# The low part of a weight unit is written over the raw unit: eight raw slots in place of four raw and four low ones

## The chip, the cores and the metric

The kernel runs on the eight cores of one Trainium2 chip, four cores on each of two dies. Each core has a tensor engine (TensorE, PE in the profile), a vector engine (VectorE, DVE), a scalar engine (ScalarE, ACT), GpSimd (POOL), and a queue engine that issues transfers (SyncE, SP). A core's sixteen DMA engines move data between the chip's memory (HBM) and the core's own memory. All eight cores run the same program on their own share of the tokens, and no core talks to another. The time of a run is that of the slowest core in device microseconds; where several runs are compared it is their median.

## The reference, cut to what matters

One decoder layer in fp32: a mixing part (pooling and a gated convolution), cross-attention over 256 memory rows, and a squared-ReLU MLP. Each core takes 64 of the 512 prompt tokens and 4 tokens of one sample, so nearly all the work is a few tokens times large weight matrices.

```python
h = rms(x, norm_mix);  proj = h @ w_in            # 2048 x 4096
x = x + concat(pool(u), conv(bg, cg, v)) @ w_out   # 2048 x 2048
k, v = rms(mem) @ w_k, rms(mem) @ w_v              # outputs, 256 rows
q = rms(x, norm_attn) @ w_q
x = x + attend(q, k, v) @ w_o
hm = rms(x, norm_mlp) @ w_up                       # 2048 x 8192
x = x + square(relu(hm)) @ w_down                  # 8192 x 2048
y = rms(x, norm_final)
```

## The kernel before

Weights go through the core as 242 units of 128 partitions x 2048 columns of fp32, 1 MB each, in the order of the stages: mix (32 units, numbers 0 to 31), out (16), k_slice (2), q (16, from 50), k (16, from 66), v (16, from 82), o (16, from 98), up (64) and down (64, from 178). The products are made with a format of reduced precision (fp32r), and to keep fp32's precision each unit is split into a high part and a low part: high is a cast of the raw unit, low is raw minus high. TensorE then multiplies high tokens by high weights, low tokens by high weights and high tokens by low weights; in k and v the tokens' two parts share one pass.

So each unit passes through four hands:

1. SyncE issues its load into a raw slot (line 457). The slots are taken in turn. There are four (`RING`), and from the o stage on four more (`more_raw`), which lie where attention data lay before. Before a slot is loaded again, SyncE waits until the low part of its former unit is written (line 452), since that is when the raw data have had their last reader. The first load into an extra slot waits for TensorE to have used the last unit that still needs that room.
2. ScalarE waits for the load and casts the unit in two halves into a high slot (`cut`, line 626). There are four high slots (`SPLIT`); from unit 4 on ScalarE first waits until TensorE has used the unit four before.
3. VectorE subtracts, half by half (`low`, line 666, called by its own `cut`), from the raw slot and the high slot into a low slot, of which there are four as well, in step with the high ones. It needs no wait of its own for the low slot, as the high slot's wait covers it.
4. TensorE multiplies (line 1000) and then counts the unit as used (`units_used`).

Each engine does its work in the order in which the program writes it, and so does SyncE's queue. Four other loads stand in SyncE's queue between those of the units: the memory rows (2 MB, ahead of unit 8), the pooling map (1 MB, ahead of unit 9), the cached keys (2 MB, ahead of unit 54) and the cached values (2 MB, ahead of unit 92). The cached values wait until TensorE has used the first block of the v stage, unit 85, because they lie where the turned memory rows were.

The rest of the layer is set among the units by tables of lags: after unit n, ScalarE and VectorE first cut later units and then do their share of a part. In the v stage such a part is `mem_mix`: TensorE makes 16 small products into a side bank (line 1136), ScalarE writes their high part (line 581), VectorE their low part (line 802), and TensorE's next 16 products into that bank wait for it. In the out stage the memory rows are turned by 32 transposes between the units, with two more operations of ScalarE and of VectorE after each unit.

Of the kernel before, what the change touches and what calls it, by code (L numbers as in the profile page):

```python
# [28 lines left out]
P = 128  # L29
# [25 lines left out]
RING = 4  # L55
# [220 lines left out]
def build(nc, weights, mem, w_pool, own, cache_k, cache_v, x_t, params, band, state_pool, state_conv,  # L276
          y_t, kv_out, pool_prompt, conv_prompt, pool_sample, conv_sample):
    ctx = ExitStack()
    with ctx:
# [7 lines left out]
        def at(name, shape, dtype, offset):  # L287
            return nc.alloc_sbuf_tensor_at(name, shape, dtype, offset=offset)
# [7 lines left out]
        RAW = new("raw", [P, RING, UNIT])  # L296
        HIGH = new("high", [P, SPLIT, UNIT], F32R)
        LOW = new("low", [P, SPLIT, UNIT], F32R)
# [42 lines left out]
        MORE_RAW = [at(f"more_raw_{pair}", [P, EXTRA, UNIT], F32, mix_at + pair * KT * 4 * OWN * 4) for pair in range(2)]  # L341
# [58 lines left out]

        def wait_filled(eng, *key):
            bank, n = FILL[key]
            eng.wait_ge(filled[bank], n + 1)
# [23 lines left out]
        with nc.Block() as block:  # L427

            @block.sync
            def _(sp):  # L430
# [3 lines left out]
                for n in range(SPLITS):  # L434
# [15 lines left out]
                    if before is not None:  # L450

                        sp.wait_ge(low_ready, HALVES * (before + 1))
                    elif slot >= RING:

                        sp.wait_ge(units_used, EXTRA_FROM[(slot - RING) // EXTRA][1] + 1)
# [30 lines left out]
            def _(act):  # L486
# [130 lines left out]
                def cut(n):  # L617

                    slot, count, _ = SLOTS[n]
                    act.wait_ge(raw_loaded[slot], 16 * count)  # L620
                    if n >= SPLIT:

                        act.wait_ge(units_used, n - SPLIT + 1)
                    for half in range(HALVES):
                        cols = slice(HALF * half, HALF * half + HALF)
                        act.activation(HIGH[:, n % SPLIT, cols], raw(n)[:, cols], ACT.Copy).then_inc(high_ready, 1)  # L626
# [23 lines left out]
            def _(dve):  # L650
# [17 lines left out]
                def cut(n):  # L668

                    for half in range(HALVES):  # L670
                        cols = slice(HALF * half, HALF * half + HALF)
                        dve.wait_ge(high_ready, HALVES * n + half + 1)
                        low(LOW[:, n % SPLIT, cols], raw(n)[:, cols], HIGH[:, n % SPLIT, cols]).then_inc(low_ready, 1)

# [201 lines left out]
            def _(pe):  # L876
# [50 lines left out]
                def slice_unit(stage, i):  # L927

                    n = FIRST[stage, 0] + i
                    slot = n % SPLIT  # L930
                    if i == 0:
                        pe.wait_ge(mem_split, CH)
                    cut = [w[:, slot, :].rearrange("p (k n) -> p k n", n=P) for w in (HIGH, LOW)]
# [9 lines left out]
                def unit(b, i):  # L943
# [3 lines left out]
                    slot = n % SPLIT  # L947
# [17 lines left out]
                    high, low = (w[:, slot, :].rearrange("p (k n) -> p k n", k=tiles) for w in (HIGH, LOW))  # L965
# [279 lines left out]
```

## Time and profile before

The kernel takes 865.21 us, the median of three runs (864.04 to 868.37). The profiled execution took 864.5 us; its slowest core's span, from the first to the last instruction, is 862.7 us.

| Engine | busy us | share of the span | instructions |
|---|---|---|---|
| PE (matmul) | 791.3 | 92% | 3606 |
| DVE | 662.2 | 77% | 743 |
| ACT | 562.7 | 65% | 698 |
| POOL | 5.7 | 1% | 14 |

| Group | count | mean ns | busy us |
|---|---|---|---|
| L666 DVE low from raw, high | 340 | 1222 | 397.2 |
| L626 ACT high from raw | 340 | 1053 | 336.8 |
| L666 DVE low from more_raw, high | 144 | 1224 | 167.2 |
| L626 ACT high from more_raw | 144 | 1051 | 143.3 |

The core reads 262.18 MB from HBM, 305 GB/s over the span. The share of an engine is an average over stages with different limits; a busy TensorE is not one at its peak, since its products overlap and their ends are modelled. So what a stretch is limited by is read from what its engines wait for and from how many products it makes in a microsecond. The granted clock is given as a share of TensorE's full speed of 2.4 GHz.

### The profile page before, as it was taken

The page shows a single profiled execution, that of the slowest core. Times are in us where ns is not written, and L with a number is a line of the kernel's source. Part 1 is how long each engine was busy: PE and PEld are TensorE (multiplying, and loading weights), DVE is VectorE, ACT ScalarE, POOL GpSimd, SP SyncE. Part 2 cuts the span into 40 slices and gives each one's busy share as a digit, 9 for nine tenths or more (in the row PEclk, how much of TensorE's full clock was granted, in tenths as well). Part 3 has the DMA queues.
Part 4 walks back from the last instruction along what each step waited for, and adds up shares of the span by engine and source line. Part 5 has one row for each costly group of instructions (what it writes and reads, how often), then busy time and mean ns, then how long its engine had stood idle before and what let it go on. Part 6 is the DMA issues. An engine that isn't in the chain of part 4 may idle for free.

```text
span 862.7 us, 9391 instructions; the slowest of 8 cores (848.3 to 862.7 us)
## 1 busy us (share of the span) xinstructions
PE 791.3 (92%) x3606; PEld 511.4 (59%) x3606; DVE 662.2 (77%) x743; ACT 562.7 (65%) x698; POOL 5.7 (1%) x14
## 2 busy tenths in 40 slices
PE   4969999998997779979997999999999999999994
PEld 2536655665554668968664566666656655565552
DVE  6657788978786857566878787777778988887775
ACT  5475666866675746365765687766676877776662
POOL 0000000000000000000000000000000000000000
PEclk9878899999898989897887898888888999999997
DMA  9989999998997764599999999999999999999992
GB/s 273 315 297 278 335 313 315 343 296 307 318 341 246 270 209 147 161 322 335 323 348 350 304 326 336 345 343 333 346 343 336 343 348 344 335 333 350 348 350 38
DMA packets 38732, 264.00 MB, mean 306 GB/s; under 512 B 6353, under 2 KB 6993, under 8 KB 7200
## 3 DMA queue, kind: packets, MB, share of 16 engines
q1 hardware_dynamic: 38256, 262.57, 90.8%
q0 software_dynamic: 432, 0.84, 0.3%
q8 instruction: 28, 0.46, 0.2%
q14 instruction: 16, 0.13, 0.1%
HBM read 262.18 MB, written 1.22 MB: 305 GB/s over the span
## 4 chain that ended last, share of the span: by engine, by line
PE 53%; DMA 23%; DVE 16%; ACT 6%; issue 1%; SPq 0%; DVEq 0%; ACTq 0%
PE main L1000 44%; DMA raw<-weights 16%; DVE low L666 11%; DMA raw<-own 7%; ACT high L626 3%; PE scores L1117 2%; PE main L924 1%; PE side L1136 1%; PE scores L1105 1%; PE scores L1095 1%; PE side L1030 1%; DVE folded_sum L688 1%; DVE squares_summed L693 1%; PE scores L924 1%; PE side L1021 1%
## 5 line engine op out<-in xcount | busy, mean ns | idle before, releaser
L666 DVE TENSOR_TENSOR low<-raw,high 128x1024 fp32r<-128x1024 f32 x340 | 397.2, 1222 | 112.0 <-ACT high L626 111.0
L626 ACT ACTIVATE high<-raw 128x1024 fp32r<-128x1024 f32 x340 | 336.8, 1053 | 89.1 <-DMA raw<-weights 54.0
L1000 PE MATMUL main<-high,tokens 128*68 128x512 f32 x896 | 260.1, 415 | 6.8 <-issue 4.6
L1000 PEld LDWEIGHTS main<-high,tokens 128*68 128x68 f32 x896 | 130.5, 148 | 94.1 <-issue 6.6
L666 DVE TENSOR_TENSOR low<-more_raw,high 128x1024 fp32r<-128x1024 f32 x144 | 167.2, 1224 | 15.3 <-ACT high L626 14.8
L626 ACT ACTIVATE high<-more_raw 128x1024 fp32r<-128x1024 f32 x144 | 143.3, 1051 | 43.3 <-PE main L1000 30.1
L1000 PE MATMUL main<-low,tokens 128*68 128x512 f32 x448 | 148.2, 414 | 1.6 <-DVE low L666 1.0
L1000 PE MATMUL main<-high,hidden 128*68 128x512 f32 x512 | 139.4, 394 | 0.6 <-ACT high L626 0.6
L1000 PEld LDWEIGHTS main<-high,hidden 128*68 128x68 f32 x512 | 70.2, 138 | 48.6 <-ACT high L626 2.2
L1000 PEld LDWEIGHTS main<-low,tokens 128*68 128x68 f32 x448 | 65.0, 147 | 49.6 <-DVE low L666 7.9
L1000 PE MATMUL main<-low,hidden 128*68 128x512 f32 x256 | 79.9, 393 | 0.5
L518 ACT ACTIVATE main_out<-main 68x512 f32<-68x512 f32 (+1 forms) x52 | 28.3, 592 | 56.1 <-PE main L1000 55.5
L1000 PE MATMUL main<-high,mix_high 128*70 128x512 f32 (+2 forms) x128 | 45.1, 437 | 10.9 <-ACT high L626 7.3
L1000 PEld LDWEIGHTS main<-low,hidden 128*68 128x68 f32 x256 | 34.9, 138 | 25.9 <-DVE low L666 3.2
L1000 PE MATMUL main<-low,mix_high 128*70 128x512 f32 (+2 forms) x128 | 44.9, 435 | 3.1 <-DVE low L666 3.0
L1000 PE MATMUL main<-high,mix_low 128*70 128x512 f32 (+2 forms) x128 | 44.5, 432 | 0.0
L1000 PEld LDWEIGHTS main<-high,mix_high 128*70 128x70 f32 (+2 forms) x128 | 20.0, 161 | 24.5 <-ACT high L626 8.7
L1000 PEld LDWEIGHTS main<-low,mix_high 128*70 128x70 f32 (+2 forms) x128 | 20.4, 161 | 17.1 <-DVE low L666 4.7
L1000 PEld LDWEIGHTS main<-high,mix_low 128*70 128x70 f32 (+2 forms) x128 | 20.5, 161 | 13.2 <-issue 2.4
L1000 PE MATMUL main<-high,mem_mixed 128*128 128x512 f32 x64 | 27.3, 426 | 1.1 <-issue 0.6
L1136 PE MATMUL side<-probs_turned,mem_rows 128*128 128x128 f32 x128 | 19.4, 314 | 9.3 <-DVE mem_mixed L802 4.5
L1000 PE MATMUL main<-low,mem_mixed 128*128 128x512 f32 x64 | 26.3, 411 | 0.0
(132 smaller groups left out, 543.2 us busy)
## 6 DMA issues: line engine op xcount, KB each, us to landing
raw<-weights SPq DMA_DIRECT2D x112, 1024.0 KB, 9.0
more_raw<-weights SPq DMA_DIRECT2D x64, 1024.0 KB, 12.2
raw<-own SPq DMA_DIRECT2D x58, 1024.0 KB, 8.7
more_raw<-own SPq DMA_DIRECT2D x8, 1024.0 KB, 12.0
mem_rows<-mem SPq DMA_DIRECT2D x1, 2048.0 KB, 15.6
cached_keys<-cache_k SPq DMA_DIRECT2D x1, 2048.0 KB, 16.2
cached_values<-cache_v SPq DMA_DIRECT2D x1, 2048.0 KB, 14.6
pool_map<-w_pool SPq DMA_DIRECT2D x1, 1024.0 KB, 19.2
```

What stands on the lines that cost most here:

```text
L518: act.activation(MAIN_OUT[0:rows, c, :], main_bank(b, c)[0:rows, :], ACT.Copy).then_inc(copied, 1)
L626: act.activation(HIGH[:, n % SPLIT, cols], raw(n)[:, cols], ACT.Copy).then_inc(high_ready, 1)
L666: return dve.tensor_tensor(ins_out, whole, high.bitcast(F32), ALU.subtract)
L688: return dve.tensor_reduce(FOLDED_SUM[:, ks, :], rows, AX.X, ALU.add)
L693: dve.tensor_reduce(SQ_SUM[:, p, 0:t], SQ[:, piece(p), 0:t].rearrange("p k t -> p t k"), AX.X, ALU.add).then_inc(summed, 1)
L924: ins = pe.matmul(KV_SUMS[n][a], cols, rows, start=k == 0 and x == 0, stop=k == KT - 1 and x == 2)
L1000: ins = pe.matmul(main_bank(b, c)[0:rows, :], tokens, w[:, kk, 512 * c:512 * c + 512], start=start and x == 0, stop=stop and x == len(pass ...
L1021: ins = pe.transpose(turned(F[:, c, :], PK, P)[:, x, :], MAIN_OUT[:, c, P * x:P * x + P], ident)
L1030: ins = pe.transpose(out[:, x, :], MAIN_OUT[0:T, c, P * x:P * x + P], ident[0:T, 0:T])
L1095: ins = pe.matmul(rows, SAMPLE_Q[:, HT * h + x, :], CACHE_K[:, HT * h + x, :], start=x == 0, stop=x == HT - 1)
L1117: ins = pe.matmul(SCORES[pair + 1], q[:, k, :, :].rearrange("p h t -> p (h t)"), rows[:, k, :], start=k == 0 and x == 0, stop=k == KT - 1 ...
L1136: ins = pe.matmul(out[:, P * kk:P * kk + P], MEMR[:, mt, P * k:P * k + P], PT[:, pair + 1, mt, :], start=mt == 0, stop=mt == MT - 1)
```

## The change

The raw slots become eight, and each has a second name with the type of a low part at the same address. VectorE writes the low part of a unit over the raw unit from which it subtracts, so there are no low slots any more; the four high slots stay. The room is the same: eight raw slots and four high ones, where four raw, four high and four low ones were. The same holds for the four extra slots. A slot's data now have their last reader when TensorE has used the unit, so SyncE's wait ahead of a load is for that.

```diff
-RING = 4
+RING = 8
@@ tiles
-        RAW = new("raw", [P, RING, UNIT])
+        raw_at = room(RING * UNIT * 4)
+        RAW, RAW_LOW = (at(name, [P, RING, UNIT], dtype, raw_at) for name, dtype in (("raw", F32), ("low", F32R)))
         HIGH = new("high", [P, SPLIT, UNIT], F32R)
-        LOW = new("low", [P, SPLIT, UNIT], F32R)
...
+        MORE_RAW, MORE_LOW = ([at(f"{name}_{pair}", [P, EXTRA, UNIT], dtype, mix_at + pair * KT * 4 * OWN * 4) for pair in range(2)]
+                              for name, dtype in (("more_raw", F32), ("more_low", F32R)))
...
+        def low_of(n):
+            slot = SLOTS[n][0]
+            return RAW_LOW[:, slot, :] if slot < RING else MORE_LOW[(slot - RING) // EXTRA][:, (slot - RING) % EXTRA, :]
@@ SyncE
                     if before is not None:
-                        sp.wait_ge(low_ready, HALVES * (before + 1))
+                        sp.wait_ge(units_used, before + 1)
@@ VectorE, cut
-                        low(LOW[:, n % SPLIT, cols], raw(n)[:, cols], HIGH[:, n % SPLIT, cols]).then_inc(low_ready, 1)
+                        low(low_of(n)[:, cols], raw(n)[:, cols], high_of(n)[:, cols]).then_inc(low_ready, 1)
```

TensorE reads its low operand through the same `low_of(n)`. The instructions of TensorE, VectorE and ScalarE stand in the order they had; what differs is on SyncE's queue. Its beginning, before: `waits` names the semaphores for which a row waits, `x39` is that many rows alike.

```order
L432 DMA residual<-x_t 128x332 x4
L433 DMA par<-params 128x440
L457 DMA raw<-weights 128x2048 x4
L457 DMA raw<-weights 128x2048 [waits low_ready] x4
L437 DMA mem_rows<-mem 128x4096
L457 DMA raw<-weights 128x2048 [waits low_ready]
L439 DMA pool_map<-w_pool 128x2048
L457 DMA raw<-weights 128x2048 [waits low_ready] x39
```

The same place after the change:

```order
L441 DMA residual<-x_t 128x332 x4
L442 DMA par<-params 128x440
L466 DMA raw<-weights 128x2048 x8
L446 DMA mem_rows<-mem 128x4096
L466 DMA raw<-weights 128x2048 [waits units_used]
L448 DMA pool_map<-w_pool 128x2048
L466 DMA raw<-weights 128x2048 [waits units_used] x39
```

Eight loads without a wait stand where four did, and the memory rows follow them at once. The second place is SyncE's queue from the q stage to the o stage, with the cached values ahead of unit 92. Before:

```order
L444 DMA cached_keys<-cache_k 128x4096 [waits units_used,rows_stored]
L457 DMA raw<-own 128x2048 [waits low_ready] x38
L448 DMA cached_values<-cache_v 128x4096 [waits units_used]
L457 DMA raw<-own 128x2048 [waits low_ready] x6
L457 DMA more_raw_94<-own 128x2048 [waits units_used] x2
```

After:

```order
L453 DMA cached_keys<-cache_k 128x4096 [waits units_used,rows_stored]
L466 DMA raw<-own 128x2048 [waits units_used] x38
L457 DMA cached_values<-cache_v 128x4096 [waits units_used]
L466 DMA raw<-own 128x2048 [waits units_used] x6
L466 DMA more_raw_94<-own 128x2048 [waits units_used] x2
```

The loads stand where they stood; what they wait for has changed, and the unit whose slot they take is eight before them instead of four.

## Rows read from the trace of the kernel before

**Rows 1.** the page's chain that ended last, shares of the span

```profile
PE 53%; DMA 23%; DVE 16%; ACT 6%; issue 1%; SPq 0%; DVEq 0%; ACTq 0%
```

**Rows 2.** the cores, their spans and mean granted clocks

```profile
core 0: 858.0 us, clock 0.919
core 1: 862.7 us, clock 0.916
core 6: 862.2 us, clock 0.931
```

**Rows 3.** waits of SyncE's queue: total us, times, longest

```profile
SPq L457 <- DVE low L666: 733.3, 234, 12.7
```

**Rows 4.** line 1000's products by stretch

```profile
134.00:186.00 52.00, 47.30 (x192) 25.47 (x190) 1.00 0.97 318
233.00:252.00 19.00, 18.02 (x74) 9.47 (x73) 1.00 1.01 343
476.00:671.00 195.00, 192.86 (x768) 114.05 (x767) 0.88 0.99 335
671.00:757.00 86.00, 85.69 (x373) 51.04 (x372) 1.00 1.00 342
763.00:849.00 86.00, 84.88 (x360) 48.72 (x360) 1.00 0.92 317
```

**Rows 5.** ScalarE's waits from 118 to 186 us

```profile
ACT high L626 <- DMA raw<-weights: 12.3, 12, 2.7
```

**Rows 6.** ScalarE's waits from 204 to 262 us

```profile
ACT high L626 <- DMA raw<-own: 17.9, 14, 3.3
```

**Rows 7.** ScalarE's waits from 762 to 850 us

```profile
ACT high L626 <- DMA more_raw<-weights: 12.8, 12, 2.2
ACT high L626 <- DMA raw<-weights: 11.9, 12, 1.6
```

**Rows 8.** VectorE by stretch: length, busy (count), clock, DMA share, GB/s

```profile
134.00:186.00 52.00, 46.46 (x60) 1.00 0.97 318
```

**Rows 9.** ScalarE's timeline at the start: start, us, what, idle before

```profile
24.38 2.01 ACT L626 ACTIVATE high<-raw 128x1024 fp32r<-128x1024 f32 x2 [0.46 <-DMA raw<-weights]
34.95 2.01 ACT L626 ACTIVATE high<-raw 128x1024 fp32r<-128x1024 f32 x2 [1.58 <-DMA raw<-weights]
```

**Rows 10.** all engines by stretch in v; columns PE, PEld, DVE, ACT, POOL

```profile
355.00:363.00 8.00, 8.00 (x51) 7.47 (x50) 3.58 (x7) 4.84 (x8) 0.00 (x0) 0.81 0.13 52
363.00:382.00 19.00, 16.96 (x102) 14.05 (x101) 13.02 (x20) 11.25 (x20) 0.55 (x1) 1.00 0.85 273
```

**Rows 11.** SyncE's timeline in v

```profile
363.28 0.43 SPq L448 DMA_DIRECT2D cached_values<-cache_v  x1
```

**Rows 12.** ScalarE's timeline in v

```profile
381.50 2.00 ACT L626 ACTIVATE high<-raw 128x1024 fp32r<-128x1024 f32 x2 [4.44 <-DMA raw<-own]
```

**Rows 13.** VectorE's timeline in v

```profile
382.59 2.36 DVE L666 TENSOR_TENSOR low<-raw,high 128x1024 fp32r<-128x1024 f32 x2 [4.37 <-ACT high L626]
384.87 1.12 DVE L802 SCALAR_TENSOR_TENSOR mem_mixed<-side,par,mem_mixed 128x128 fp32r<-128x128 f32 x4
```

**Rows 14.** TensorE's timeline in v, core 1

```profile
348.13 0.40 PE L1000 MATMUL main<-high,mem_mixed 128*128 128x512 f32 x1
...
386.05 3.54 PE L1136 MATMUL side<-probs_turned,mem_rows 128*128 128x128 f32 x16 [3.44 <-DVE mem_mixed L802]
```

**Rows 15.** TensorE's timeline in v, core 0

```profile
381.33 2.05 PE L1136 MATMUL side<-probs_turned,mem_rows 128*128 128x128 f32 x16
```

**Rows 16.** TensorE's timeline in v, core 6

```profile
386.80 3.38 PE L1136 MATMUL side<-probs_turned,mem_rows 128*128 128x128 f32 x16 [4.17 <-DVE mem_mixed L802]
```

**Rows 17.** DMA issues by line: KB each, median us to landing

```profile
cached_values<-cache_v SPq DMA_DIRECT2D x1, 2048.0 KB, 14.6
```

**Rows 18.** VectorE's groups by form: busy us, mean ns, idle before

```profile
L702 DVE TENSOR_TENSOR gained<-gained,rstd 128x272 f32<-128x272 f32 x12 | 4.8, 439 | 0.1
L663 DVE TENSOR_TENSOR gained<-residual,par 128x272 f32<-128x272 f32 x12 | 4.8, 444 | 0.0
```

More of the change, by code:

```diff
@@ L340, in build @@
         PM = [at(f"mem_mixed_{pair}", [P, KT, 2, 2 * OWN], F32R, mix_at + pair * KT * 4 * OWN * 4) for pair in range(2)]
-        MORE_RAW = [at(f"more_raw_{pair}", [P, EXTRA, UNIT], F32, mix_at + pair * KT * 4 * OWN * 4) for pair in range(2)]
+        MORE_RAW, MORE_LOW = ([at(f"{name}_{pair}", [P, EXTRA, UNIT], dtype, mix_at + pair * KT * 4 * OWN * 4) for pair in range(2)]
+                              for name, dtype in (("more_raw", F32), ("more_low", F32R)))
         assert EXTRA * UNIT <= KT * 4 * OWN
@@ L399, in raw, with high_of @@
             return RAW[:, slot, :] if slot < RING else MORE_RAW[(slot - RING) // EXTRA][:, (slot - RING) % EXTRA, :]
+        def low_of(n):
+            slot = SLOTS[n][0]
+            return RAW_LOW[:, slot, :] if slot < RING else MORE_LOW[(slot - RING) // EXTRA][:, (slot - RING) % EXTRA, :]
+        def high_of(n):
+            return HIGH[:, n % SPLIT, :]
         def wait_filled(eng, *key):
@@ L625, in cut @@
                         cols = slice(HALF * half, HALF * half + HALF)
-                        act.activation(HIGH[:, n % SPLIT, cols], raw(n)[:, cols], ACT.Copy).then_inc(high_ready, 1)
+                        act.activation(high_of(n)[:, cols], raw(n)[:, cols], ACT.Copy).then_inc(high_ready, 1)
                 for p in range(PIECES):
@@ L929, in slice_unit @@
                     n = FIRST[stage, 0] + i
-                    slot = n % SPLIT
                     if i == 0:
                         pe.wait_ge(mem_split, CH)
-                    cut = [w[:, slot, :].rearrange("p (k n) -> p k n", n=P) for w in (HIGH, LOW)]
+                    cut = [w.rearrange("p (k n) -> p k n", n=P) for w in (high_of(n), low_of(n))]
                     for k in range(KT):
@@ L946, in unit @@
                     n = FIRST[b] + i
-                    slot = n % SPLIT
                     before = BLOCKS.index(b) - 2
@@ L964, in unit @@
                     total = {"k": HT, "down": FT}.get(stage, KT)
-                    high, low = (w[:, slot, :].rearrange("p (k n) -> p k n", k=tiles) for w in (HIGH, LOW))
+                    high, low = (w.rearrange("p (k n) -> p k n", k=tiles) for w in (high_of(n), low_of(n)))
                     for kk in range(tiles):
```

## The prediction

> **What bounds the kernel now.** I read the cores first, then the chain, the waits of the load queue, and ScalarE's waits for data stretch by stretch. The slowest core is core 1, with 862.7 us; cores 6 and 0 stand at 862.2 and 858.0 [rows 2], so a gain counts only where all of them have it. The chain gives TensorE 53% and DMA 23% [rows 1]: neither binds alone, so each stretch must be asked. SyncE's queue, which issues one load of 1 MB for each weight unit, sits behind VectorE's `low` for 733.3 us in 234 waits [rows 3]: a load is sent when a raw slot comes free, not when the DMA engines are. Whether that hurts is told by ScalarE, the first reader of a unit. It waits for a landing 12.3 us in the out stage (and the end of mix), 17.9 us in q, and 12.8 + 11.9 = 24.7 us at the end of the down stage [rows 5 to 7]. In the up stage and the first half of down TensorE is the limit. Rows 4 count the main products (line 1000); their columns are start:end, length, TensorE busy (count), weight loads busy (count), granted clock, DMA share, GB/s. 768 records in 195 us are 3.94 per us at a granted clock of 0.88; 373 in 86 us are 4.34 per us at 1.00 (full speed, 2.4 GHz); at the end of down 360 in 86 us are only 4.19, still at 1.00: there the data are late.
>
> **The change, part by part.** Let u be a unit's number. Before, the load of u+8 waits until `low` of u+4 is written; that needs `high` of u+4, and ScalarE writes that only when TensorE has used u (4 high slots). After, the same load waits for the use of u directly. So with the same 8 units of room the new wait is met by the same event, but without the two casts and two subtractions of a unit (1053 and 1222 ns each in the table of groups), and whatever stands ahead of them on ScalarE and VectorE. With the 4 extra slots of the later stages it is u+12 and the argument is the same; the first loads into the extra slots keep their wait. No load may start later than before; up to 8 can stand in front of TensorE even when VectorE is behind. No instruction is added; the subtraction has its old operands and another destination.
>
> *In place.* No `low` is written over its own input in this trace. The nearest rows are one multiplication that writes over its input, 439 ns, and its twin that doesn't, 444 ns, on 272 columns [rows 18]. Scaled to 1024 columns the difference is -19 ns, times 484 instructions -9 us of VectorE's busy time at best; the same size the other way would be +9 us. Nearly all of this lies beside TensorE, so I take 0; only in out, where VectorE is nearly full, 32 x 19 ns = 0.6 us could show.
>
> *Start.* Eight loads go out at once where four did. Units 4 and 7 are met by ScalarE at 24.38 and 34.95 us, (34.95 - 24.38) / 3 = 3.5 us apart, each after a wait for DMA [rows 9]: the engines are busy already and the bytes ahead of each unit stay the same. I take 0; between -1 and +1.
>
> *Out (134 to 186 us).* 192 products at 4.34 per us would need 44.2 of the 52 us, but the transposes of the memory rows stand between them, and VectorE is busy 46.46 of the 52 [rows 4, 8]. So the gain is between 0 and 52 - 46.46 = 5.5 us, not the 12.3 us that ScalarE waits. I take 1, near the low end, as TensorE's own 192 + 48 small ones leave little.
>
> *q (233 to 252).* 74 products in 19 us are 3.89 per us; at 4.34 they need 17.1, a gain of 2; at the rate of the up stage, 3.94, they need 18.8, a gain of 0.2. Above, 17.9 us of waits [rows 6] can't all be gained, since ScalarE has slack; I keep 0.2 to 5 and take 2.
>
> *v (355 to 392).* The queue's other loads stay where they are. The 2 MB of cached values wait for the use of the first v block in both kernels. Before, the DMA engines are nearly idle from 355 to 363 us (share 0.13, 52 GB/s) [rows 10]: unit 91 waits for a `low`, though unit 83, whose use will free its slot, is done when the next one begins at 348.13 [rows 14]. Then unit 91, the 2 MB (issued 363.28, 14.6 us to landing) and unit 92 follow each other [rows 11, 17]. Unit 92 arrives only at 381.50, when ScalarE has sat idle 4.44 us; its `low` runs from 382.59; behind that in VectorE's order stands the `mem_mixed` of 384.87; and TensorE waits 3.44 us for it and then runs 16 small products in 3.54 us [rows 12 to 14]. Core 0, without this wait, runs them in 2.05 us [rows 15]. After, unit 91 is in before the 2 MB are sent; at the 342 GB/s of rows 4, 3.1 MB take 9.2 us, so with some 2 us to start unit 92 is there by about 374. That is 7 us sooner than 381.50, more than the wait. Next late is the small chain product, cast, subtraction itself, for which I leave 0.5 us: gain 3.44 + (3.54 - 2.05) - 0.5 = 4.4 us on core 1. On core 6 it is 4.17 + (3.38 - 2.05) - 0.5 = 5.0 [rows 16], on core 0 nothing.
>
> *End of down.* The lead of the landings over TensorE, which was 0 at the end, grows by what the idle 355 to 363 us bring in. 360 products at 4.34 per us need 82.9 of 86 us: gain 3.0. Lower bound 0 (no lead left); upper bound 7 us, the sooner landing in v, on a core that runs short earlier.
>
> *Sum.* Core 1: 1 + 2 + 4.4 + 3 = 10.4, so 862.7 becomes 852.3. Core 6: 862.2 - 11 = 851.2. Core 0: 858.0 - 6 = 852.0. The slowest is 852.3; the profiled run took 864.5, 1.8 more than its span, so 854.1; the median of the runs, 865.2, is 0.7 above that run, so **854.8 us**.
>
> **A rule against it.** The trace shows 0.88 of the clock in the up stage, where TensorE is never out of work, and 1.00 in q after 233 and at the end, where it waits for data [rows 4]; yet also 1.00 from 671 to 757, where it doesn't wait. The Trainium skill (TensorE: Matmul & The Clock Gate, "Seeing it yourself") says that with dense products on several cores of a die a current limit takes the die's clock to 13/16, and that it depends on the data. By that rule a TensorE that is better fed may get a lower clock. It fits the up stage, and the 1.00 of down only by way of the data: there the products read values that a ReLU has set to zero in part. By it out and q would give about nothing.
>
> **Rivals.**
> *The clock takes out and q.* Both run at 3.94 per us and the end stays as it is: gain 0.2 + 4.4 on core 1; core 0, without the v wait, then sets the time at 857.8, core 1 at 858.1. That is 858.1 + 1.8 + 0.7 = 860.6 us. For it: the 0.88 of the up stage. Against it: 1.00 in out, where TensorE is busy 47.30 of 52 us.
> *The clock falls in down (the slower side).* Where TensorE no longer runs short, from 671 on, it gets the rate of the up stage: (373 + 360) / 3.94 = 186 us instead of 172, 14 lost against 4.6 gained: 864.5 + 9.4 + 0.7 = 874.6. It decides once a third of down is at that rate. Against it: 671 to 757 is already fully fed, at 1.00.
> *The lead is lost.* From about 400 us on the DMA engines are busy without a gap (shares 0.99 and 1.00) [rows 4]. If the early loads only move waiting from one place to another, and the v wait has another cause than unit 92, nothing is left: 865. For it: 342 GB/s can't be raised by issuing sooner. Against it: the share of 0.13, which is time at which nothing was on its way.
> *More than I count.* Out gives 4, q 4 and the end 5 on every core: 848.
>
> **How the numbers follow.** Forecast 0.67, clock in out and q 0.12, lead lost 0.09, clock in down 0.06, more 0.06. The range of 848 to 864 takes in the forecast's own (850 to 860), the first rival and the larger gain; it leaves out the slower case and most of the lost lead. About 0.5%, or 4.3 us, is what a measurement of this kernel can tell from no change; faster by over that is below 860.9. Faster: 0.67, half of the first rival's 0.12, 0.06, and 0.01 of the lost lead, 0.80. Same: 0.06 + 0.07 = 0.13. Slower: 0.06 + 0.01 = 0.07.
>
> **What would show it.** SyncE waits for TensorE's products instead of `low`. The DMA share from 355 to 363 rises well above 0.13. ScalarE's wait of 4.44 us and TensorE's of 3.44 us in v are gone on cores 1 and 6. ScalarE's 24.7 us at the end shrink to under 10 and the products there come at 4.3 per us. The forecast is wrong if `low` takes clearly longer than 1222 ns, if the granted clock in q or down falls below what rows 4 show, or if v keeps its wait though unit 92 is in.

## The result, and the profile after

The changed kernel takes 852.50 us, the median of 10 runs (850.04 to 854.49); the kernel before, on the same chip, 864.94. The ratio is 0.985, with a 95% interval of 0.983 to 0.987: 1.5% faster. The prediction was 854.8 us with a range of 848 to 864. The total and its sign held. Of the way there, some steps held, some failed, and two terms were missing: the wait for the sample's queries (a gain) and the wait for the last stores (a loss).

The profiled execution took 852.21 us. The cores' spans and mean granted clocks, where [rows 2] answer to them:

```profile
core 1: 848.3 us, clock 0.910
core 2: 850.4 us, clock 0.911
...
die 0 (median of its cores): 849.6 us, clock 0.910
die 1 (median of its cores): 844.8 us, clock 0.925
```

Cores 1 and 6, the slowest before, gained 14.4 and 15.4 us (core 6 now takes 846.8), core 0 9.0 (849.0). The slowest is now core 2, with 850.4, so the program's span lost 862.7 - 850.4 = 12.3 us. A single core's span is not a constant: core 2 lies between 839.9 and 850.4 us over the executions of the changed kernel, so a split by core is that of one execution. The die medians before were 857.8 and 854.8, so they gained 8.2 and 10.0.

The chain that ended last, on the page of the changed kernel (core 3, 850.3 us), to be held against [rows 1]: TensorE's share goes from 53% to 79%, that of DMA from 23% to 4%.

```profile
PE 79%; DVE 9%; DMA 4%; ACT 4%; issue 1%; SPq 0%; DVEq 0%; ACTq 0%
```

The waits of SyncE's queue on core 1 (total us, times, longest), which answer to [rows 3]:

```profile
SPq L466 <- PE main L1007: 669.6, 223, 12.9
...
SPq L457 <- PE main L933: 11.7, 1, 11.7
...
SPq L436 <- DMA y_t<-gained: 8.0, 1, 8.0
```

The loads now wait for TensorE's products and no longer for `low`. The queue still waits 669.6 us there: eight units hold the slots, and it waits to send the ninth. The second row is the wait ahead of the cached values, the third that of the program's end for the last stores. Both come back below.

The main products on core 1 by stretch, as in [rows 4] (start:end, length, TensorE busy, weight loads busy, granted clock, DMA share, GB/s):

```profile
233.00:252.00 19.00, 18.84 (x74) 12.01 (x72) 0.85 1.01 344
476.00:671.00 195.00, 192.56 (x770) 113.81 (x769) 0.89 1.00 341
...
763.00:832.00 69.00, 68.77 (x298) 40.77 (x296) 1.00 0.86 295
```

In q again 74 products fit into 19 us, but the clock is 0.85 where it was 1.00. They are not the same 74, as the changed kernel is some 4 us further on in its work there. In the up stage almost nothing moved. At the end of down 298 products in 69 us are 4.32 per us, where [rows 4] gave 4.19.

The subtraction that writes over its own input, from the table of groups of the same page (count | busy us, mean ns | idle before):

```profile
L675 DVE TENSOR_TENSOR low<-raw,high 128x1024 fp32r<-128x1024 f32 x388 | 450.0, 1220 | 92.0 <-ACT high L635 91.6
```

1220 ns, and 1222 before: in place costs nothing and brings nothing.

**A ledger of core 1.** The same events of TensorE in both traces show where its 14.4 us came from. These are timeline rows (start, us, what, idle before), first of the kernel before:

```profile
133.36 0.63 PE L1000 MATMUL main<-low,mix_high 128*68 128x512 f32 x2
192.33 0.66 PE L1030 MATMUL side<-par,main_out 68*128 68x68 f32 x8
257.62 0.66 PE L1030 MATMUL side<-par,main_out 68*128 68x68 f32 x8
264.23 7.12 PE L1095 MATMUL scores<-cached_keys,sample_queries 128*4 128x256 f32 x32 [3.22 <-DVE queries L666]
369.41 2.02 PE L1136 MATMUL side<-probs_turned,mem_rows 128*128 128x128 f32 x16 [0.94 <-ACT probs_turned L572]
465.18 0.61 PE L917 MATMUL scores<-squares_summed,par 128*128 128x68 f32 x4
850.47 0.61 PE L917 MATMUL scores<-squares_summed,par 128*128 128x68 f32 x4
```

and of the changed one:

```profile
131.63 0.70 PE L1007 MATMUL main<-low,mix_high 128*68 128x512 f32 x2
188.86 0.73 PE L1037 MATMUL side<-par,main_out 68*128 68x68 f32 x8
251.67 0.66 PE L1037 MATMUL side<-par,main_out 68*128 68x68 f32 x8
255.31 4.50 PE L1102 MATMUL scores<-cached_keys,sample_queries 128*4 128x256 f32 x32 [1.06 <-DVE queries L675]
358.06 2.02 PE L1143 MATMUL side<-probs_turned,mem_rows 128*128 128x128 f32 x16 [1.62 <-ACT probs_turned L581]
371.37 2.05 PE L1143 MATMUL side<-probs_turned,mem_rows 128*128 128x128 f32 x16
449.54 0.71 PE L926 MATMUL scores<-squares_summed,par 128*128 128x68 f32 x4
833.30 0.61 PE L926 MATMUL scores<-squares_summed,par 128*128 128x68 f32 x4
```

| Stretch on core 1 | before | after | sooner in all | gained here | priced at |
|---|---|---|---|---|---|
| start and mix, to the end of its last products | 133.99 | 132.33 | 1.7 | 1.7 | 0 |
| out, to the side products behind its last block | 192.33 | 188.86 | 3.5 | 1.8 | 1 |
| q, to the side products behind its last block | 257.62 | 251.67 | 6.0 | 2.5 | 2 |
| hand-off, to the start of the sample's scores | 264.23 | 255.31 | 8.9 | 3.0 | not named |
| these 32 products, to their end | 271.35 | 259.81 | 11.5 | 2.6 | not named |
| k, to v's first attention group | 369.41 | 358.06 | 11.4 | -0.2 | not named |
| v, to the end of its fourth group | 389.59 | 373.42 | 16.2 | 4.8 | 4.4 |
| o, to the norm behind it | 465.18 | 449.54 | 15.6 | -0.5 | not named |
| up and down, to the last norm | 850.47 | 833.30 | 17.2 | 1.5 | 3.0 |
| last norm, stores, end | 862.7 | 848.3 | 14.4 | -2.8 | not named |

The ends in the table are start plus length of a row; v's fourth group before is the 386.05 + 3.54 of [rows 14]. The two surprises are the hand-off (5.6 us for the two rows together) and the last 15 us, where 2.8 us are given back.

**The hand-off.** ScalarE's timeline, core 1, before:

```profile
259.90 2.00 ACT L626 ACTIVATE high<-raw 128x1024 fp32r<-128x1024 f32 x2 [1.12 <-DMA raw<-own]
...
262.76 0.66 ACT L602 ACTIVATE queries<-side 128x256 fp32r<-128x256 f32 x2
```

The sample's queries stand in ScalarE's order behind the cut of a unit (unit 69, counted along the cuts) that the stage needs only later, and that cut waits 1.12 us for data, after other cuts that had waited. TensorE has no more products that it may run: it idles 3.22 us. Then the granted clock falls. All engines of core 1 before, by stretch (PE busy, PEld, DVE, ACT, POOL, granted clock, DMA share, GB/s):

```profile
261.00:264.00 3.00, 0.01 (x1) 0.00 (x0) 3.00 (x6) 3.00 (x6) 0.00 (x0) 0.82 1.05 360
264.00:268.00 4.00, 3.77 (x16) 1.25 (x18) 2.54 (x3) 1.31 (x2) 0.00 (x0) 0.50 1.00 334
```

0.50 is the lower of the two levels, 1.2 GHz, and the 32 products take 7.12 us. The same place on ScalarE after the change:

```profile
253.46 0.66 ACT L611 ACTIVATE queries<-side 128x256 fp32r<-128x256 f32 x2
```

The row has no idle time ahead of it, nor have the cuts from 248.71 on, and the queries come 9.3 us sooner. TensorE waits 1.06 us and the products take 4.50 us. So it is on all eight cores: waits of 2.55 to 3.56 us with products of 4.50 to 7.13 us before, 0.94 to 1.47 with 4.50 after.

**v.** SyncE's timeline on core 1 after the change:

```profile
350.29 0.33 SPq L457 DMA_DIRECT2D cached_values<-cache_v  x1
350.66 11.64 SPq L466 DMA_DIRECT2D raw<-own  x6
```

And the DMA engines ahead of it, one stretch (start:end, length, granted clock, DMA share, GB/s):

```profile
344.00:350.30 6.30, 1.00 0.00 0
```

Unit 91 no longer stands right ahead of the 2 MB, and unit 92 is sent 0.4 us behind them, where before it went out at 366.08, 2.8 us behind the 363.28 of [rows 11]. ScalarE cuts unit 92 at 365.73 without a wait, where it had sat idle 4.44 us until 381.50 [rows 12]; TensorE's 3.44 us [rows 14] are gone, and the fourth group takes 2.05 us instead of 3.54. Before, five of the eight cores wait ahead of this group (0.2 to 4.2 us), after none does.

**The tail.** The last four stores go out 854.91 - 837.74 = 17.2 us sooner on core 1, but the wait for them is 8.0 us instead of 5.3 (9.0 on core 2, 3.8 before). Core 0 starts the same wait 4.0 us away from core 1 before and 0.5 us away after; what that has to do with it comes up below. SyncE's row of the four issues on core 1, before:

```profile
854.91 2.12 SPq L461 DMA_DIRECT2D y_t<-gained  x4
```

The same row after:

```profile
837.74 2.11 SPq L470 DMA_DIRECT2D y_t<-gained  x4
```

### The profile page after: what moved, and what is told of

Same layout as the page of the kernel before. It is cut to its first block, busy times and chain, and to the rows that moved or that the text cites. A ratio compares the mean times of both kernels' runs of the same rounds, so it can differ in the third digit from the quotient of the medians.

```text
span 850.3 us, 9391 instructions; the slowest of 8 cores (842.8 to 850.4 us)
## 1 busy us (share of the span) xinstructions
PE 785.2 (92%) x3606; PEld 514.7 (61%) x3606; DVE 660.5 (78%) x743; ACT 559.9 (66%) x698; POOL 5.6 (1%) x14
## 2 busy tenths in 40 slices
DMA packets 38732, 264.00 MB, mean 310 GB/s; under 512 B 6353, under 2 KB 6993, under 8 KB 7200
## 4 chain that ended last, share of the span: by engine, by line
PE 79%; DVE 9%; DMA 4%; ACT 4%; issue 1%; SPq 0%; DVEq 0%; ACTq 0%
PE main L1007 70%; DVE low L675 5%; DMA raw<-weights 4%; PE scores L1124 2%; ACT high L635 2%; PE side L1143 1%; PE scores L1112 1%; PE main L933 1%; PE side L1037 1%; DVE folded_sum L697 1%; DVE mem_mixed L811 1%; PE scores L933 1%; ACT main_out L527 1%; PE side L1028 1%; DVE squares_summed L702 1%
## 5 line engine op out<-in xcount | busy, mean ns | idle before, releaser
L675 DVE TENSOR_TENSOR low<-raw,high 128x1024 fp32r<-128x1024 f32 x388 | 450.0, 1220 | 92.0 <-ACT high L635 91.6
L635 ACT ACTIVATE high<-raw 128x1024 fp32r<-128x1024 f32 x388 | 381.9, 1052 | 67.7 <-DMA raw<-weights 39.9
L675 DVE TENSOR_TENSOR more_low<-more_raw,high 128x1024 fp32r<-128x1024 f32 x96 | 111.9, 1221 | 11.1 <-ACT high L635 11.1
L1007 PE MATMUL main<-low,tokens 128*68 128x512 f32 x344 | 114.2, 415 | 0.5 <-DVE low L675 0.3
L635 ACT ACTIVATE high<-more_raw 128x1024 fp32r<-128x1024 f32 x96 | 95.4, 1051 | 25.9 <-PE main L1007 20.9
L1007 PEld LDWEIGHTS main<-low,tokens 128*68 128x68 f32 x344 | 50.8, 149 | 36.2 <-DVE low L675 2.8
L1007 PE MATMUL main<-high,mix_high 128*70 128x512 f32 (+2 forms) x128 | 44.4, 432 | 11.4 <-ACT high L635 7.1
L1007 PE MATMUL main<-low,hidden 128*68 128x512 f32 x168 | 52.3, 392 | 0.0
L1007 PE MATMUL main<-more_low,tokens 128*68 128x512 f32 x104 | 34.5, 416 | 0.0
L1007 PEld LDWEIGHTS main<-low,hidden 128*68 128x68 f32 x168 | 23.2, 138 | 15.7
L1007 PE MATMUL main<-more_low,hidden 128*68 128x512 f32 x88 | 27.5, 394 | 0.0
## 6 DMA issues: line engine op xcount, KB each, us to landing
raw<-own SPq DMA_DIRECT2D x60, 1024.0 KB, 10.4
```

Source lines behind the costliest of these rows:

```text
L635: act.activation(high_of(n)[:, cols], raw(n)[:, cols], ACT.Copy).then_inc(high_ready, 1)
L675: return dve.tensor_tensor(ins_out, whole, high.bitcast(F32), ALU.subtract)
L1007: ins = pe.matmul(main_bank(b, c)[0:rows, :], tokens, w[:, kk, 512 * c:512 * c + 512], start=start and x == 0, stop=stop and x == len(pass ...
```

## The experiments

The theory was that the whole gain is the event for which a load waits: TensorE's use of the unit instead of the low part of a later one. The rivals were that writing in place, or the new places of the slots, brings something by itself, and that the gain sits in one place (v) and not in several. Later runs ask what the hand-off and the tail are worth. Runs of different rows below were on different chips, so each is compared with the kernel before on its own chip.

### The old event with the new layout (e1_old_event)

Eight slots and in place, but each load also waits for the `low` for which it waited before. `slots` takes the length of the ring as an argument:

```diff
+LOW_OF = [before for _, _, before in slots(4)]
...
+                    if LOW_OF[n] is not None:
+                        sp.wait_ge(low_ready, HALVES * (LOW_OF[n] + 1))
```

> The layout of the changed kernel (eight slots, low written in place), but every load also waits for the event for which it waited before: the low part of the unit whose slot the old four-slot plan would have given it. Theory A (only the moment of the loads counts): the time goes back to that of the kernel before, 865 us, between 862 and 867, and ScalarE's waits for data in q (17.9 us) and at the end of down (24.7 us) come back. Rival B (writing in place, or the other addresses, gives the gain): it stays at 852.5.

Measured: 866.77 against 868.85 us, ratio 0.998 (0.996 to 1.000). The longest of the waits of SyncE's queue on core 1:

```profile
SPq L467 <- DVE low L678: 584.0, 184, 12.8
```

The sample's scores on TensorE's timeline, core 1:

```profile
262.57 7.30 PE L1105 MATMUL scores<-cached_keys,sample_queries 128*4 128x256 f32 x32 [3.15 <-DVE queries L678]
```

With the old event the gain is gone, and the waits of the kernel before are back; on core 1 ScalarE waits for data 18.2 us from 204 to 262 us, where [rows 6] gave 17.9, and 16.5 + 8.5 = 25.0 us from 762 us on, where [rows 7] gave 24.7. Layout and in place are worth at most 0.4%, and nothing that this shows. The theory stands.

### The new event from v on only, and ahead of v only (e2_early_new, e3_late_new)

In e2_early_new the loads ahead of v have the new event and those from v on the old one; e3_late_new is the reverse.

```diff
-                    if LOW_OF[n] is not None:
+                    if LOW_OF[n] is not None and n >= FIRST["v", 0]:    # e2; in e3: n < FIRST["v", 0]
```

> The new event for the loads of units 0 to 81 (mix, out, q, k), the old one from the v stage on. By the two traces the use of the last k unit is some 10 us sooner in the changed kernel: theory A with that split expects 855 to 858 us (10 gained early, the v wait and the end of down given up). The prediction's own split (out 1, q 2, nothing in k) expects 861 to 862. Rival B: 852.5.

> The reverse: the old event for units 0 to 81, the new one from the v stage on. Theory A with the traces' split (v 4.8 on the cores that wait there, end of down 3, about 3 lost again after the last product) expects 859 to 862 us. The prediction's split (v 4.4 and end 3.0) expects 857 to 858. Rival B: 852.5.

Measured, on the chip of e1: early 862.91 us, ratio 0.993 (0.990 to 0.995); late 862.76, ratio 0.993 (0.991 to 0.995). Each half is worth about 0.7%, so the gain sits in both. Their sum, 0.73 + 0.67 = 1.4%, is near the 1.5% of the whole; but the whole change was measured on other chips, where it gave 1.5% and, in e11 below, 0.7%, so that the halves add up is not shown on one chip. TensorE's timeline on core 1 in e2, the fourth v group:

```profile
376.30 2.88 PE L1146 MATMUL side<-probs_turned,mem_rows 128*128 128x128 f32 x16 [2.92 <-DVE mem_mixed L814]
```

In e3, the sample's scores and the fourth v group:

```profile
263.53 6.13 PE L1105 MATMUL scores<-cached_keys,sample_queries 128*4 128x256 f32 x32 [2.90 <-DVE queries L678]
...
381.00 2.05 PE L1146 MATMUL side<-probs_turned,mem_rows 128*128 128x128 f32 x16
```

Where the old event holds, its wait is there: in v with e2, where six of the eight cores wait 1.1 to 3.7 us, and at the hand-off with e3, on all eight (2.9 to 3.5 us). In e3 no core waits in v, and in e2 the hand-off has 1.1 to 1.5 us, as in the changed kernel. In e1, which has the old event everywhere, seven cores wait in v (0.2 to 3.7 us), but core 1 runs its fourth group without the wait, as core 0 did before [rows 15]: the v wait falls on some cores in some executions, and counts where such a core is the slowest.

### The old event for the loads ahead of the hand-off (e4_k_old, e12_k_old_again)

The loads of units 58 to 69 alone wait for the old event.

```diff
+                    if LOW_OF[n] is not None and FIRST["q", 1] <= n <= LAST["k", 1]:
```

> The new event everywhere but for the loads of units 58 to 69 (the second half of q and the first two k blocks), which keep the old one. The trace after has TensorE wait 1.06 us instead of 3.22 ahead of the sample's scores and run their 32 products in 4.50 instead of 7.12 us. If that is because VectorE's share of the fold of q stands behind a low part whose data come late, the wait comes back and the time is 856 to 859 us. If the lead built up in out and mix is enough to carry over it, it stays at 852 to 853.

Measured: 858.45 us, ratio 0.988 (0.986 to 0.990). Most of the gain is left; the interval overlaps that of the whole change, which was measured on another chip, so by time alone the hand-off's share isn't told. The one execution that was traced took 2120.25 us, so its trace can't be held against the others. For a trace the same kernel was run once more, on another chip:

> The kernel of e4_k_old once more, for a usable trace (its time was 0.9877 of the kernel before, between the two cases that were expected). If the loads of units 58 to 69 matter by the wait ahead of the sample's scores, this wait is about 3 us again and the products take 6 to 7 us; if not, it is about 1 us.

Measured: 858.11 us, and 867.71 for the kernel before beside it. TensorE's timeline on core 1, the sample's scores:

```profile
250.84 7.13 PE L1105 MATMUL scores<-cached_keys,sample_queries 128*4 128x256 f32 x32 [3.23 <-DVE queries L678]
```

The wait is back, 2.5 to 3.5 us on all cores, with products of 4.50 to 7.13 us, though every other load has the new event. These twelve loads carry the hand-off.

### Is it ScalarE's order? (e5_before_fold, e8_before_fold2)

Both are the kernel before with its old event. A lag of 1 moves the queries of q ahead of the cut behind which they stand: in e5 on VectorE alone, in e8 on ScalarE and VectorE.

```diff
-ACT_LAG = {"conv": 4, "fold_out": 1, "sample_out": 4}
-DVE_LAG = {"conv": 4, "fold_out": 1, "probs": 1, "pool_diff": 3}
+ACT_LAG = {"fold_q": 1, "conv": 4, "fold_out": 1, "sample_out": 4}                  # e8 only
+DVE_LAG = {"fold_q": 1, "conv": 4, "fold_out": 1, "probs": 1, "pool_diff": 3}       # e5 and e8
```

> The kernel before with one number changed: VectorE does its share of the fold of q one unit earlier in its order (after its cut of unit 68 instead of 69 for the last q block), so ahead of the low part for which it waits there. The loads are untouched. If the wait of 3.22 us ahead of the sample's scores is VectorE's order behind a late low part, it falls to about 1 us, the 32 products run in about 4.5 instead of 7.12 us, and the time falls by 3 to 5 us, to 860 to 862. If the wait has another cause, the time stays at 865.

Measured: 868.34 against 866.13 us, ratio 1.001 (0.999 to 1.004): no gain. VectorE's timeline on core 1 shows what it waits for:

```profile
262.42 0.17 DVE L832 COPY sample_queries<-side 128x16 f32<-128x16 f32 x1 [2.66 <-ACT queries L602]
```

So my first reading, that VectorE's order held the queries up, fell: the releaser `DVE queries` in TensorE's row is the last link only, and the link behind it is ScalarE.

> The kernel before with ScalarE's and VectorE's shares of the fold of q both one unit earlier in their orders (after their cuts of unit 68). In the run with VectorE's share alone moved, VectorE waited 2.66 us for ScalarE's queries, which stand behind ScalarE's cut of unit 69, and that waits for its data. If this is the cause, TensorE's wait ahead of the sample's scores (3.2 us before) falls under 1 us, its 32 products run in about 4.5 us, and the time falls by 3 to 5 us, 0.4 to 0.6%. If that wait has another cause, or what follows takes the time back, the time stays within 0.2%.

Measured: 864.57 against 867.74 us, ratio 0.996 (0.994 to 0.998). ScalarE's timeline on core 1:

```profile
256.90 0.64 ACT L602 ACTIVATE queries<-side 128x256 fp32r<-128x256 f32 x2
258.10 2.00 ACT L626 ACTIVATE high<-raw 128x1024 fp32r<-128x1024 f32 x2 [0.56 <-DMA raw<-own]
```

TensorE's timeline, the sample's scores:

```profile
259.33 4.50 PE L1095 MATMUL scores<-cached_keys,sample_queries 128*4 128x256 f32 x32
```

The queries now stand ahead of the cut that waits, TensorE's idle time is gone on all cores and the 32 products take 4.50 us on all. With the loads as late as before, order alone gives 0.43%, 3.7 us. The hand-off's mechanism is shown from both sides: later loads bring the wait back (e12), another order takes it away (e8).

### The final stores in larger pieces (e6_packed_out, e7_before_packed)

The result is normalized into a tile without the gaps between the rows, so that a store has pieces of 4 x 272 = 1088 bytes. In e6 on the changed kernel, in e7 on the one before.

```diff
+        Y = at("final", [P, KT, T], F32, norm_at + KT * (TH - T) * 4)
...
-                    sp.dma_start(y_t[:, piece(p), :], XG[:, piece(p), 0:T]).then_inc(y_stored, 16)
+                    sp.dma_start(y_t[:, piece(p), :], Y[:, piece(p), :]).then_inc(y_stored, 16)
...
-                        dve.tensor_tensor(XG[:, piece(p), 0:t], XG[:, piece(p), 0:t],
+                        dve.tensor_tensor(Y[:, piece(p), :] if norm == FINAL else XG[:, piece(p), 0:t], XG[:, piece(p), 0:t],
```

> The changed kernel, with the final result written without gaps, so that a partition's share of a store is one piece of 1088 bytes instead of four of 272. In the trace after the change the last stores take 9.0 us from the last issue to the end on core 1 and 10.0 on core 2, against 6.2 and 4.8 before. If small pieces of four cores that end together hold each other up, the tail falls to 4 to 6 us and the time by 3 to 5, to 848 to 850. If the tail has another cause (a fixed latency of a store), it stays at 852.5.

> The kernel before with the same packed final result. There the cores end at different times, and the stores take 4.8 to 6.2 us from the last issue. If the cores' stores hold each other up only when they come together, the gain here is 0 to 1 us (864 to 865); if small pieces are slow in themselves, it is as large as in the changed kernel, 3 to 5 us.

Measured, on one chip: e6 848.79 against 866.13 us, ratio 0.977 (0.970 to 0.984); e7 861.97, ratio 0.995 (0.992 to 0.997). The page of the changed kernel, its packets and the issues of the stores (KB each, median us to landing):

```profile
DMA packets 38732, 264.00 MB, mean 310 GB/s; under 512 B 6353, under 2 KB 6993, under 8 KB 7200
...
y_t<-gained SPq DMA_DIRECT2D x4, 136.0 KB, 7.1
```

The same lines of e6:

```profile
DMA packets 37196, 264.00 MB, mean 311 GB/s; under 512 B 4305, under 2 KB 5457, under 8 KB 5664
...
y_t<-final SPq DMA_DIRECT2D x4, 136.0 KB, 2.0
```

The wait of e6 at its end, on SyncE's queue of core 1:

```profile
SPq L437 <- DMA y_t<-final: 1.4, 1, 1.4
```

6353 - 4305 = 2048 pieces of 272 bytes became 512 of 1088. The wait is 1.4 to 1.5 us on all cores of e6 and 1.4 to 1.6 in e7, where it was 4.1 to 9.0 and 3.8 to 5.3. The rival that stores are slow only when the cores end close together falls for the most part: with small pieces every core waits at least 3.6 us. But the traces show that closeness comes on top. Take the nine traces with 272-byte pieces (before, after, e1, e2, e3, e5, e8, e11, e12), and for each of their 72 cores the distance to its neighbour (0 and 1, 2 and 3, 4 and 5, 6 and 7) at the start of this wait, its span less the wait. Where the two are at most 1.3 us apart, the wait is 6.3 to 9.1 us (20 cores); from 2.2 to 2.7 us apart it is 5.3 to 7.0 (8 cores); over 3.3 us apart it is 3.6 to 5.4 (44 cores). With packed stores it is 1.4 to 1.6 us in e9 too, where cores 0 and 1 end together. No run moved a core on purpose, so this is an order seen in the traces and not an experiment. That packing gains more on the changed kernel (2.3 less 1.5%, 0.8%) than on the one before (0.5%) compares chips and is not told by these times.

### Both, and the cached values later (e9_packed_fold, e10_packed_fold_cache, e11_changed_again)

e9 is the changed kernel with packed stores and both lags. e10 also moves the cached values three units later in SyncE's queue, since the DMA share of 0.00 from 344 to 350 us stands at their wait of 11.7 us:

```diff
-    "mem": 0, "w_pool": 1, "cache_k": 4, "cache_v": 11, "extra_0": 0, "extra_1": 8, "fold": 2,
+    "mem": 0, "w_pool": 1, "cache_k": 4, "cache_v": 14, "extra_0": 0, "extra_1": 8, "fold": 2,
```

> The changed kernel with the packed final result and both shares of the fold of q one unit earlier. The packed result is worth 0.5 to 0.9% by the two runs with it. Of the q fold only about 1 us of waiting is left after the change, so it adds 0 to 1 us: 846 to 849 where the kernel before takes 865.

> The same with the load of the cached values three units later in SyncE's queue, behind unit 94 in place of unit 91, so that its wait for the first v block (11.7 us in the trace after) no longer holds back the loads of units 92 to 94. If the cores that still wait for data at the end of down (6 and 7 were the last in the packed run, 847.8 and 845.1 us) set the time, their end comes 2 to 4 us sooner: 844 to 846. If the rate of TensorE sets it everywhere, nothing changes.

e11 is the changed kernel itself on this chip.

> The changed kernel itself again, beside the others on the same chip: 0.985 of the kernel before. It serves as the measure for the packed runs; its stores at the end should again take longer than 2.3 us.

Measured, on one chip where the kernel before takes 867.74 us: e9 851.97, ratio 0.983 (0.980 to 0.985); e10 854.18; e11 861.23 (856.55 to 869.03), ratio 0.993 (0.989 to 0.997). The DMA engines of e9 on core 1, from 348 to 354 us (length, granted clock, DMA share, GB/s):

```profile
348.00:354.00 6.00, 0.81 0.00 0
```

The same stretch in e10:

```profile
348.00:354.00 6.00, 0.81 0.48 175
```

In e10 the loads go on through this stretch, at the 0.5 of the stretches ahead of it, and nothing is gained (854.18 against 851.97 us). e9 itself, at 0.983, falls a little short of what was expected (846 to 849 where the kernel before takes 865, 0.978 to 0.982). In this stretch idle DMA engines cost nothing that can be measured. That this is because enough units stand ready in front of TensorE there is argued, not shown.

e11 missed what I expected: on this chip the change gains 0.7%, half of the first comparison. What its trace shows is a lower clock, by the list of the cores:

```profile
die 0 (median of its cores): 854.3 us, clock 0.898
```

against 0.910 on the first chip (die 1: 0.920 against 0.925). The mechanism is the same: the hand-off's wait is 1.1 to 1.5 us with products of 4.50 on all cores, and no core waits in v. The kernel before gets a lower clock on this chip too (0.902 on die 0, the median of its runs, against 0.918 in the first trace), and takes 867.74 us against 864.94, 2.8 more, where the changed kernel takes 8.7 more. A kernel that TensorE holds up more would lose more by a lower clock; that fits, but no run separates it. e9 keeps 1.7% at 0.897, but its waits for stores are 1.4 to 1.6 us where those of e11 are 3.9 to 7.0, so it doesn't tell. Why e11 gains half stays open, as does the spread of its times: the longest, 869.03, had die 1 at 0.877 to 0.897, the others lie between 856.55 and 863.22. e9 beats both kernels there. e6 is the fastest time measured, on another chip. Whether the lags add anything to the packed stores isn't told, since no run had the packed stores alone on the chip of e9.

## Why the prediction was right, and where it was not

**The event (held).** The reasoning on which the sum rests, that the load of a unit waits for the same use by TensorE but without the casts and subtractions between, is what e1 shows: the event alone is the gain. *In place* at 0 held, 1220 ns against 1222.

**Start at 0 (too low).** 1.7 us on core 1 by the end of mix, 0.7 above its upper bound. Which part of mix gives it the runs don't separate.

**Out at 1 (too low).** 1.8 us, within the bounds of 0 to 5.5. I took a value near the low end because TensorE had little left; it had somewhat more.

**q at 2 (size right by luck).** 2.5 us to the mark behind its last block. But the way to it was a higher rate from 233 us on, and that failed. The same work, from the side products behind q's first block to the first product of k, takes 18.95 us before (233.47 to 252.42) and 18.48 after (229.05 to 247.53): 0.5 us where 2 were priced, at a clock of 1.00 before and 0.88 after. The rest comes from elsewhere: 1.0 us ahead of that, up to q's first block, and 1.1 us in the first 16 products of k, which stand ahead of the mark and where TensorE waited 0.53 us for a `low` before and waits for none after. The first rival spoke of just this, a TensorE that is better fed and gets a lower clock, and in this window it was right, with 0.2 us named; the text had called a fall of q's clock below [rows 4] a sign that the forecast is wrong, and that sign came. One more row of the changed kernel, all products of core 1 (PE busy, granted clock, DMA share, GB/s):

```profile
239.00:252.00 13.00, 13.00 (x56) 0.82 1.00 341
```

The Trainium skill (TensorE: Matmul & The Clock Gate, "Seeing it yourself") says that dense products on several cores of a die bring the die's clock down to 13/16, or 0.81. The 0.82 of this row, which all four cores of die 0 show, agrees; on die 1 it is 0.88 to 0.89. The 1.00 at the end of down, where TensorE is busy 68.77 of 69 us, agrees only by way of the data, as the prediction had it; no run here changed the data.

**The hand-off (the step that was missing).** Worth 5.6 us on core 1, more than any term of the sum; for the whole program e8 gives 3.7 us by order alone. The prediction counted ScalarE's 17.9 us of waits in q [rows 6] as slack against the rate of products, and asked how many products fit into a window. It did not ask what stands *behind* the waiting cut on ScalarE. There stand the queries, and for them TensorE has nothing to do in the meantime. The row with the 3.22 us was in the trace of before. And the price was not the wait alone: 3.0 us of wait and order, and 2.6 us because the products after it ran at half clock.

**v at 4.4 (held, for part of the reason).** 4.8 us on core 1. That unit 92 lands sooner, and that TensorE's wait goes with it, is as predicted, and e2 and e3 together show that the event in v is the cause. The sign that was to show it misleads: the DMA share from 355 to 363 is 0.98 after, but only because everything stands 11 us sooner. The idle stretch is still there, at 344 to 350 with a share of 0.00, ahead of the cached values' own wait. The early loads did not fill it, they moved it in front of the 2 MB, and in e10 filling it gained nothing.

**End of down at 3.0 (the rate held, the net is half, the reason failed).** The rate of products rose as forecast, from 4.19 to 4.32 per us (4.3 was named): at 4.32, 360 products take 83.3 of 86 us, so 2.7 us are gained there. But from the norm behind o to the last norm only 1.5 us are left. Up takes 0.3 us more (202.57 us before, 202.87 after, from that norm to the first product of down). Of the other 0.9 us, lost in the first part of down, some goes to its start, where the clock is 0.81 for the first 5 us (from 652.4) and 20 products are made, while before it was 0.93 (from 667.7) with 22. The reason was that the idle stretch of the DMA engines in v would be filled; it was not, so where the lead of the landings comes from the traces don't place. ScalarE's waits there were to fall under 10 us; on core 1 they are

```profile
ACT high L635 <- DMA raw<-weights: 13.5, 13, 1.6
ACT high L635 <- DMA more_raw<-weights: 6.4, 6, 2.1
```

together 19.9 instead of 24.7 [rows 7]. The lead did not grow as far as I thought, but ScalarE's slack covers these waits: TensorE is busy 68.77 of 69 us.

**The tail (not named, missed).** 2.8 us given back on core 1 and 5.2 on core 2, the slowest, in waits for stores of 272-byte pieces, which are longer where a neighbouring core stores at the same time, as cores 0 and 1 and cores 2 and 3 do in this execution.

**The clock in down (the slower side) did not come:** 1.00 in both from 671 us on. **The lead lost did not come** either: e3, with the new event from v on alone, keeps 0.7%.

In the sum: core 1 was priced at 10.4 us and gained 14.4, the missing hand-off (5.6) and the missing tail (-2.8) being most of the difference; start and out (2.5 together), q and v (0.9) and down (-1.5) make up the rest, with -0.7 from k and o. The slowest core is another one now, so the span of the program moved by 12.3 and the median of the runs by 12.4. The total was close in part by luck: what was missing was of both signs, and q's price came true by another way.

## What to carry to other kernels

Let a load wait for the earliest event that frees its slot: a wait on a later link (here a subtraction on VectorE) brings in whatever stands ahead of that link in its engine's order. When a wait for data is priced, look behind it on the same in-order engine: a late cut costs little in front of other cuts and much in front of the one small step for which TensorE idles, where 3 us of idle time were followed by products that took up to 7 us instead of 4.5. And look at the last stores of a program: nothing runs beside them, and here larger pieces gave 0.5% (e7).

## What the runs showed of the hardware

Stores of the same 136 KB took 7.1 us in the median to land in pieces of 272 bytes and 2.0 us in pieces of 1088 (the changed kernel and e6), and 4.9 and 1.9 us in the kernel before and e7. The traces show 3.5 times (7.1 to 2.0) and 2.6 times (4.9 to 1.9), so for these stores the measurement decides. Part of it goes with a neighbouring core that stores at the same time: over nine traces the wait for small pieces was 3.6 to 5.4 us where the neighbour was over 3.3 us away and 6.3 to 9.1 us where it was within 1.3 us.

After an idle time of 2.5 to 4.1 us the same 32 products of TensorE took 4.50 us in some cores and executions and up to 7.30 in others; after idle times of 0.9 to 1.5 us they took 4.50 on every core of the changed kernel, of e2, e6 and e11. The idle time is not all that counts: in e10 they took 4.50 to 5.10 us with no idle time ahead of them. And in the first pair of traces the mean granted clock of both dies fell when TensorE was better fed, from 0.918 to 0.910 and from 0.934 to 0.925. On the chip of e6 it did not: 0.914 and 0.918 there against 0.913 and 0.919 for the kernel before (medians of runs). So that some of a gain from earlier data is taken back by the clock is seen in the stretch in q, and not shown for the kernel as a whole.
